# Two transformer blocks on one core: thin products of the RWKV mixer set between dense ones, VectorE's conditioning sums spread over more steps, filler products ahead of three waits

## The chip, the cores and the metric

One core of a Trainium2 chip runs the whole program, in one launch. The core has five engines with queues of their own: TensorE (PE in the profile, PEld its weight loads) for matrix products, VectorE (DVE), ScalarE (ACT), GpSimd (POOL) and SyncE (SP), which here only issues weight loads. The engines meet at semaphores: an instruction may wait until a semaphore has reached a count. TensorE writes its products to eight banks of PSUM, from which VectorE and ScalarE read. The metric is the time of one execution in microseconds of the device, the median of several runs. A lower time is better.

## What is computed

Two blocks follow each other on 256 tokens of width 1024, all in float32. The first is a hybrid mixer with a convolutional feed-forward part. The second takes a conditioning vector `c`, has two kinds of attention, and ends in a mixture of 32 experts. The reference, cut to what matters here:

```python
# first block
h = rms_norm(x, mix_norm_g); proj = h @ w_in
qa, ka, va, pb, qm = split(proj)
out_a = sliding_window_attention(qa, ka, va)       # 6 heads, window of 128
pb = token_shift(pb, mu)                           # p + mu * (prev - p)
r, k, v, wd, ad, gd = split(pb)                    # 3 x 384 columns, 32, 32, 64
w = -softplus(-(w0 + tanh(wd) @ w2)) - 0.5         # thin product, 32 rows
a = sigmoid(a0 + ad @ a2)                          # thin product, 32 rows
g = sigmoid(gd) @ g2                               # thin product, 64 rows
kk = normalised(k * k_k); k = k * (1 + (a - 1) * k_a)
y = rwkv7_scan(r, w, k, v, -kk, kk * a)            # 6 heads of 64
y = (group_norm(y) * ln_w + ln_b + sum(r * k * r_k) * v) * g
out_m = memory_attention(qm, mk, mv)               # 4 heads, 256 memory tokens
x = x + concat(out_a, y, out_m) @ w_out
x = x + (silu(gate) * val) @ w_down                # gate, val: causal conv of h @ w_up
# second block
mod = silu(c) @ w_ada + b_ada                      # 6 vectors of 1024
# attention and experts, scaled and shifted by mod
```

## The kernel before

Each engine has one program, written by hand, in the order in which its instructions are issued. The scan of the RWKV mixer is done in chunks of 128 tokens (`c` = 0, 1): products of the decayed queries and keys ("g"), triangular blocks of 64 ("d", "off"), five levels of doubling that invert them (first "t", then "u", each in two halves), a last pair ("t6", "u6"), and then the state and the outputs of both chunks ("st", "sa", "y", "rhs1", "tr"). `RKEYS` lists these in the order in which TensorE counts them up on `r_mm`, and `RB_` gives the PSUM banks of the early ones.

Ahead of that, TensorE projects the input in pairs of 128 columns: `rpair_pe(n)` for the RWKV columns (16 products of 128x256, eight for each half of the pair), `qpair_pe(n)` for queries and keys, `va_pe` and `vm_pe` for values. `lora_pe(z)` makes the thin products of decay, a and gate (z = 0, 1, 2), three each. `turn_pe` transposes v and the scaled keys for the scan, `bsum_pe` makes the sum in `bonus_ve`, and `vt_ve` takes the mean off v.

The scan and the two attentions run as a weave: `weave(lead, other)` takes one step of the scan's generator, then one step of the generator beside it, on each engine alike (`rwkv_pe` with `beside_pe`, and so on). The scan's steps 1 to 6 are "g", 7 to 10 "d", 11 "off", 12 "rhs0"; steps 13 to 32 are the five levels, four steps each; 33 and 34 are "t6", 35 and 36 "u6", and from 37 on the state and the outputs. Beside them run `qpair_pe(2)` and `qpair_pe(3)` (steps 1 to 8), then the norms' sums (`rq_pe`: products with two columns; `ksum_pe`, `kspread_pe`) and `vm_pe`, and from step 15 on the attention's steps g = 0 to 35. `unit1_at(g)` starts one of ten attention units at each third g.

The conditioning vectors are made on the side. `w_ada` comes in 12 pieces of 2 MB. VectorE's `ada_ve(i)` multiplies the eight 128x512 parts of a piece by their element of silu(c) and adds them up, one instruction for each part (L860, L864, L868); it yields after each. Piece 0 is done by GpSimd (`ada_gp`, L833 to L843). TensorE later sums the result over the partitions (`adasum_pe`). The pieces share three slots of weights, and SyncE issues the loads in one order: ada 1, 0, 2, 3, 4, 5, out 0, out 1, ada 6, ada 7, up 0 and so on. Each waits until its slot's last content is used: ada 1 for `va_pe`, ada 0 for `qpair_pe(2)`, ada 3 for GpSimd's last sum of piece 0, ada 5 for the last part of ada 2, out 0 for that of ada 3, out 1 for that of ada 4, ada 6 for that of ada 5, and up 0 for that of ada 6. `beside_ve` says at which step VectorE does which parts; `two` does two at once.

`rwkv_gp` clears the mask tiles `MK`, `Mrb`, `MBd` and fills `XZ` and `T1` with unit matrices; they lie where inputs of the scan lay before, so it waits for those to be used. `rwkv_ve` waits on `r_z` before it writes the first of them.

After the weave come the output projection (`wout_pe`), the feed-forward part and the second block, with its experts at the end, whose weights are 192 MB.

## Time and profile before

| | us |
|---|---|
| median of 3 runs | 1099.6 (1099.22 to 1101.18) |
| the profiled execution, its own time | 1100.53 |
| its span in the profile | 1098.7 |
| TensorE busy | 916.8 (83%) |
| VectorE busy | 540.7 (49%) |
| ScalarE busy | 347.0 (32%) |
| GpSimd busy | 78.7 (7%) |

The span is the time from the first to the last instruction in the trace. The profiled execution's own time is what was measured for that same execution, and it lies within the times of the runs. The busy times overlap, so they don't add up to the span. The profile also has the clock that TensorE was granted, as a share of its full 2.4 GHz: 1.00 is full and 0.50 is 1.2 GHz, and a stretch that has both shows a mean.

### The profile page before, as it was taken

The page shows a single profiled execution, that of the slowest core. Times are in us where ns is not written, and L with a number is a line of the kernel's source. Part 1 is how long each engine was busy: PE and PEld are TensorE (multiplying, and loading weights), DVE is VectorE, ACT ScalarE, POOL GpSimd, SP SyncE. Part 2 cuts the span into 40 slices and gives each one's busy share as a digit, 9 for nine tenths or more (in the row PEclk, how much of TensorE's full clock was granted, in tenths as well). Part 3 has the DMA queues.
Part 4 walks back from the last instruction along what each step waited for, and adds up shares of the span by engine and source line. Part 5 has one row for each costly group of instructions (what it writes and reads, how often), then busy time and mean ns, then how long its engine had stood idle before and what let it go on. Part 6 is the DMA issues. An engine that isn't in the chain of part 4 may idle for free.

```text
span 1098.7 us, 19063 instructions
## 1 busy us (share of the span) xinstructions
PE 916.8 (83%) x8306; PEld 706.2 (64%) x8306; DVE 540.7 (49%) x1004; ACT 347.0 (32%) x678; POOL 78.7 (7%) x113
## 2 busy tenths in 40 slices
PE   5998999999999999999999988665667665667665
PEld 5786777579999887998889965332434333334332
DVE  4446668756888865698866743121212121211121
ACT  3421144236776634555563341010101000000001
POOL 3102711000000000132001000000000000000000
PEclk9898999989999999999999999888888787988888
DMA  9342484474463565796445989999999999999994
GB/s 334 128 164 86 144 299 145 158 232 157 154 210 127 180 241 196 236 288 186 142 152 199 429 350 421 431 429 428 428 429 428 429 428 429 429 429 429 427 430 169
DMA packets 76089, 316.69 MB, mean 288 GB/s; under 512 B 3983, under 2 KB 27824, under 8 KB 63456
## 3 DMA queue, kind: packets, MB, share of 16 engines
q1 hardware_dynamic: 71236, 302.24, 70.0%
q0 software_dynamic: 4624, 13.14, 4.0%
q8 instruction: 67, 1.10, 0.4%
q14 instruction: 22, 0.18, 0.0%
q10 hardware_dynamic: 140, 0.04, 0.0%
HBM read 312.24 MB, written 1.06 MB: 285 GB/s over the span
## 4 chain that ended last, share of the span: by engine, by line
PE 52%; DMA 30%; DVE 9%; ACT 3%; issue 2%; POOL 2%; SPq 1%; DVEq 0%; ACTq 0%
PE ps L461 50%; DMA w<-in_w_up 19%; DMA w<-in_w_gate 6%; DVE sp L1787 2%; DMA w<-in_w_down 2%; DMA w<-in_w_ada 2%; DMA xmem<-in_mem 1%; POOL w L833 1%; POOL w L836 1%; DVE w L902 1%; DMA rot<-q 1%; PE ps L546 0%; DVE rot L2148 0%; DVE q L2149 0%; PE ps L2600 0%
## 5 line engine op out<-in xcount | busy, mean ns | idle before, releaser
L461 PE MATMUL ps<-w,xg 128*32 128x256 f32 x2048 | 159.8, 476 | 107.5 <-DMA w<-in_w_up 83.2
L461 PE MATMUL ps<-hb,sp 128*128 128x256 f32 x1824 | 226.6, 285 | 0.0
L461 PEld LDWEIGHTS ps<-hb,sp 128*128 128x128 f32 x1824 | 220.8, 190 | 3.9 <-issue 3.0
L461 PEld LDWEIGHTS ps<-w,xg 128*32 128x32 f32 x2048 | 86.2, 133 | 180.0 <-issue 156.1
L1787 DVE TENSOR_TENSOR sp<-w,sp 128x1024 fp32r<-128x1024 f32 x122 | 144.3, 1220 | 39.6 <-ACT sp L1778 39.6
L1778 ACT ACTIVATE sp<-w 128x1024 fp32r<-128x1024 f32 x122 | 122.2, 1051 | 45.5 <-PE ps L461 43.4
L2759 DVE TENSOR_TENSOR cst<-ps,cst 64x256 f32<-64x256 f32 x32 | 13.7, 428 | 227.9 <-ACT cst L2691 227.9
L2691 ACT ACTIVATE cst<-ps 64x256 f32<-64x256 f32 x32 | 12.1, 377 | 329.8 <-PE ps L461 329.8
L2774 DVE TENSOR_TENSOR ost<-ps,cst 32x256 f32<-32x256 f32 x120 | 50.5, 421 | 101.4 <-PE ps L461 98.6
L461 PE MATMUL ps<-w,hts 128*32 128x256 f32 x1024 | 63.4, 388 | 13.8 <-ACT hts L2695 11.4
L461 PE MATMUL ps<-ht,w 128*128 128x256 f32 x256 | 62.4, 403 | 1.2 <-DMA w<-in_w_in 1.2
L461 PE MATMUL ps<-sp,ab 128*128 128x512 f32 x264 | 61.7, 395 | 0.0
L461 PEld LDWEIGHTS ps<-ht,w 128*128 128x128 f32 x256 | 50.6, 201 | 12.5 <-issue 3.1
L461 PEld LDWEIGHTS ps<-sp,ab 128*128 128x128 f32 x264 | 49.6, 188 | 11.4
L461 PEld LDWEIGHTS ps<-w,hts 128*32 128x32 f32 x1024 | 30.5, 111 | 35.3 <-ACT hts L2695 15.6
L461 PEld LDWEIGHTS ps<-pl,x 128*128 128x128 f32 x256 | 30.2, 191 | 11.5 <-DVE cst L2759 5.9
L461 PE MATMUL ps<-pl,x 128*128 128x128 f32 x256 | 33.9, 284 | 4.3 <-DVE cst L2759 3.8
L461 PE MATMUL ps<-sp,hb 128*128 128x256 f32 x192 | 26.9, 295 | 3.8 <-DVE hb L1815 2.0
L864 DVE SCALAR_TENSOR_TENSOR acc<-w,cpad,acc 128x512 f32<-128x512 f32 x30 | 29.4, 980 | 0.5
L461 PE MATMUL ps<-ost,pwt 128*128 128x512 f32 (+1 forms) x64 | 28.9, 594 | 0.0
L461 PEld LDWEIGHTS ps<-sp,hb 128*128 128x128 f32 x192 | 24.6, 196 | 6.1 <-DVE hb L1815 2.3
L461 PE MATMUL ps<-w,cat 128*128 128x512 f32 x64 | 27.8, 592 | 0.0
(398 smaller groups left out, 1146.8 us busy)
## 6 DMA issues: line engine op xcount, KB each, us to landing
w<-in_w_down SPq DMA_DIRECT2D x36, 2048.0 KB, 35.7
w<-in_w_gate SPq DMA_DIRECT2D x32, 2048.0 KB, 28.0
w<-in_w_up SPq DMA_DIRECT2D x32, 2048.0 KB, 32.3
w<-in_w_in SPq DMA_DIRECT2D x14, 2048.0 KB, 10.3
w<-in_w_up SPq DMA_DIRECT2D x22, 1024.0 KB, 7.7
w<-in_w_ada SPq DMA_DIRECT2D x8, 2048.0 KB, 9.7
w<-in_w_out SPq DMA_DIRECT2D x4, 2048.0 KB, 9.0
w<-in_w_ada POOLq DMA_DIRECT2D x8, 768.0 KB, 5.5
```

The source lines that it names most:

```text
L461: return q.eng.matmul(o, l, r, start=start, stop=stop, skip_group_check=True)
L833: e.tensor_tensor(w[:, k, :], w[:, k, :], bc(cpv[:, k, 0:1], [128, 512]), MUL).then_inc(s["ada_k"], 1)
L836: e.tensor_tensor(w[:, k, :], w[:, k, :], w[:, k + 1, :], ADD).then_inc(s["ada_k"], 1)
L864: e.scalar_tensor_tensor(out=a, in0=w[:, k, :], scalar=cpv[:, k, 0:1], in1=a, op0=MUL, op1=ADD).then_inc(s["ada_d"], 1)
L902: q.eng.scalar_tensor_tensor(out=o, in0=w[:, k - a, :], scalar=cpv[:, k, 0:1], in1=o, op0=MUL, op1=ADD).then_inc(s["ada_d"], 1)
L1778: q.eng.activation(half_w(j)[0][:, ks, :], src[:, ks, :], ACT.Copy).then_inc(s["hi"], 1)
L1787: q.eng.tensor_tensor(w[1][:, ks, :], src[:, ks, :], w[0][:, ks, :].bitcast(F), SUB).then_inc(s["split"], 1)
L2691: e.activation(sgl[i], psum[4 + e_ % 2][0:64, 0:256], ACT.Silu).then_inc(s["m_sg"], 1)
L2759: e.tensor_tensor(hh[i], psum[4 + e_ % 2][64:128, 0:256], sgl[i], MUL).then_inc(s["m_hh"], 1)
L2774: e.tensor_tensor(ost[g % 2][r:r + 32, 256 * j:256 * j + 256], psum[7][32 * j:32 * j + 32, 0:256], gq2[32 * j:32 * j + 32, :], MUL).then_i ...
```

## The change

On TensorE, the 16 products of `rpair_pe(2)` are cut into eight steps of two, and each of the nine thin products of `lora_pe` is followed by one such step (eight of nine). `turn_pe` moves ahead of `va_pe`, and `bsum_pe` ahead of `qpair_pe(1)`. `rq_pe(1)` and `rq_pe(2)` move into `qpair_pe(3)`, and the first quarter of `vm_pe` goes ahead of `ksum_pe`. `pace` makes two products of 128x256 with the unit matrix, whose results nobody reads. It is called ahead of three waits: before "t6", and before each of the two transposes "tr".

On VectorE, `vt_ve` comes before `bonus_ve`. Piece ada 2 had its eight parts two at a time, ahead of the attention's steps; now four of them are done there, and all that is left of the pieces 2 to 5 is done one part a step, so g = 0 to 3 hold the end of ada 2, g = 4 to 11 ada 3, 12 to 19 ada 4 and 20 to 27 ada 5. Before, g = 0 to 7 held ada 3, and g = 16 to 23 ada 5. `rwkv_ve` now waits until `Mrb` is cleared, which is the sixth count of `r_z`.

On GpSimd, `MK`, `XZ` and `T1` are done as soon as the scan's inputs and the product in `bsum_ve` are there, and only `Mrb` and `MBd` wait for `vt_ve` and `bonus_ve`. ScalarE's order follows TensorE's.

```diff
@@ -460,6 +460,10 @@
+        def pace(q, b, n, cols=256):
+            for _ in range(n):
+                mm(q, psum[b][:, 0:cols], ident, cst[:, 0:cols])
+
         def mm3(q, o, l, r, start, stop):
@@ -582,16 +586,23 @@
-        def rpair_pe(q, n):
+        def rpair_steps(q, n):
             b = n % 3
...
                 q.wait_ge(*ch.tok)
-                t = proj_pe(q, psum[b][:, 256 * h:256 * h + 256], cols8(ch, 128 if c == 4 else 512), c0, hv)
-            t.then_inc(s["rp"], 1)
-            free[b] = [(s["rp_sb"], n + 1)]
+                for k in range(0, 8, 2):
+                    t = proj_pe(q, psum[b][:, 256 * h:256 * h + 256], cols8(ch, 128 if c == 4 else 512), c0, hv, (k, k + 1))
+                    if h == 1 and k == 6:
+                        t.then_inc(s["rp"], 1)
+                        free[b] = [(s["rp_sb"], n + 1)]
+                    yield
+
+        def rpair_pe(q, n):
+            for _ in rpair_steps(q, n):
+                pass
@@ -1071,14 +1082,15 @@
-        RKEYS = [("lo", p, i) for p in range(3) for i in range(3)] + [("kk", i) for i in range(3)] + [("bs", i) for i in range(3)]
-        RKEYS += [("vt", c) for c in range(2)] + [("bt", z) for z in range(2)]
+        RKEYS = [("lo", p, i) for p in range(3) for i in range(3)] + [("kk", i) for i in range(3)]
+        RKEYS += [("vt", c) for c in range(2)] + [("bt", z) for z in range(2)] + [("bs", i) for i in range(3)]
         RKEYS += [("g", c, i, z) for c in range(2) for i in range(3) for z in range(2)] + [("d", k) for k in range(4)] + [("off", z) for z in range(2)] + [("rhs0",)]
...
         RN = {k: n + 1 for n, k in enumerate(RKEYS)}
-        RB_ = {k: (4, 5, 6)[n % 3] for n, k in enumerate(RKEYS) if k[0] in ("lo", "kk", "bs", "vt", "bt")}
+        RB_ = {k: (4, 5, 6)[n % 3] for n, k in enumerate(RKEYS) if k[0] in ("lo", "kk")}
+        RB_.update({("vt", 0): 4, ("vt", 1): 5, ("bt", 0): 6, ("bt", 1): 7, ("bs", 0): 4, ("bs", 1): 5, ("bs", 2): 6})
         HSB = 7
@@ -1132,6 +1144,7 @@
                 free[b] = [(s["r_lo"], 3 * z + i + 1)]
+                yield
@@ -1290,15 +1303,16 @@
                 return e.tensor_copy(v(dst, n), bc(C["Ic"].unsqueeze(1), [128, n, 64]))
-            q.wait_ge(s["r_T"], 6)
-            q.wait_ge(s["r_bs"], 8)
             q.wait_ge(s["r_AR"], 8)
+            q.wait_ge(s["r_bs"], 2)
             e.memset(MK, 0.0).then_inc(s["r_z"], 1)
-            e.memset(Mrb, 0.0).then_inc(s["r_z"], 1)
-            e.memset(MBd, 0.0).then_inc(s["r_z"], 1)
             q.wait_ge(s["cst2"], 32)
...
             unit(T1, 12).then_inc(s["r_z"], 1)
+            q.wait_ge(s["r_T"], 6)
+            q.wait_ge(s["r_bs"], 8)
+            e.memset(Mrb, 0.0).then_inc(s["r_z"], 1)
+            e.memset(MBd, 0.0).then_inc(s["r_z"], 1)
             ada_gp(q)
@@ -1391,6 +1405,8 @@
                 b = take(q, 4 + c)
+                if c == 0:
+                    pace(q, 4, 2)
                 q.wait_ge(s["r_u"], 10)
@@ -1483,8 +1499,9 @@
             def turn(c, b):
+                take(q, b)
+                pace(q, b, 2)
                 q.wait_ge(s["r_yv"], 4 * c + 4)
-                take(q, b)
                 for i in range(3):
@@ -1590,7 +1607,7 @@
                 e.tensor_tensor(bsv[:, :, t], bsv[:, :, t], ggv[:, :, t], MUL).then_inc(s["r_n"], 1)
-            q.wait_ge(s["r_z"], 4)
+            q.wait_ge(s["r_z"], 6)
             for c in range(2):
@@ -1677,12 +1694,17 @@
             yield from qpair_pe(q, 2)
-            yield from qpair_pe(q, 3)
             rq_pe(q, 1)
-            rq_pe(q, 2)
+            for n, _ in enumerate(qpair_pe(q, 3)):
+                if n == 1:
+                    rq_pe(q, 2)
+                yield
+            values = vm_pe(q)
+            next(values, END)
+            yield
             ksum_pe(q)
             yield
-            yield from vm_pe(q)
+            yield from values
             kspread_pe(q)
@@ -1718,6 +1740,10 @@
             next(cond, END)
+
+        def in_turn(products):
+            for one in products:
+                yield from one
@@ -1730,16 +1756,15 @@
             for g in range(4):
-                if g < 3:
-                    two(second)
+                if g < 2:
+                    next(second, END)
                 yield
...
             yield
-            rest = [ada_ve(q, i) for i in range(3, NVEC)]
+            rest = in_turn([second] + [ada_ve(q, i) for i in range(3, NVEC)])
             for g in range(A1_STEPS):
                 attn_ve(q, g)
-                if g < 24:
-                    next(rest[g // 8], END)
+                next(rest, END)
                 yield
@@ -2918,8 +2943,8 @@
             lora_sc(q, 0)
+            lora_sc(q, 1)
             rpair_sc(q, 2)
-            lora_sc(q, 1)
             lora_sc(q, 2)
@@ -2928,9 +2953,9 @@
             band_sc(q)
+            bt_sc(q)
             va_sc(q)
             qpair_sc(q, 1)
-            bt_sc(q)
             weave(rwkv_sc(q), beside_sc(q))
@@ -2997,8 +3022,8 @@
             bsum_ve(q)
+            vt_ve(q)
             bonus_ve(q)
-            vt_ve(q)
             first = ada_ve(q, 1)
@@ -3091,10 +3116,12 @@
             bias_pe(q)
-            lora_pe(q, 0)
-            rpair_pe(q, 2)
-            lora_pe(q, 1)
-            lora_pe(q, 2)
+            third = rpair_steps(q, 2)
+            for z in range(3):
+                for _ in lora_pe(q, z):
+                    next(third, END)
+            for _ in third:
+                pass
             for _ in qpair_pe(q, 0):
@@ -3103,11 +3130,11 @@
             band_pe(q)
+            turn_pe(q)
             va_pe(q)
+            bsum_pe(q)
             for _ in qpair_pe(q, 1):
                 pass
-            bsum_pe(q)
-            turn_pe(q)
             weave(rwkv_pe(q), beside_pe(q))
```

TensorE's rows at the thin gate products (`lt,lora`) and `rpair_pe(2)` (`ht_100,w_50`), with the products of the next pair (`ht_100,w_49`) behind them. Before:

```order
L461 MATMUL ps<-cst,relb 6x384
L461 MATMUL ps<-lt,lora 128x256 x3
L461 MATMUL ps<-ht_100,w_50 128x256 x16
L461 MATMUL ps<-lt,lora 128x256 x6
L461 MATMUL ps<-ht_100,w_49 128x256 x16
```

and now, the end of the stretch below the dots:

```order
L461 MATMUL ps<-cst,relb 6x384
L461 MATMUL ps<-lt,lora 128x256
L461 MATMUL ps<-ht_100,w_50 128x256 x2
L461 MATMUL ps<-lt,lora 128x256
L461 MATMUL ps<-ht_100,w_50 128x256 x2
L461 MATMUL ps<-lt,lora 128x256
L461 MATMUL ps<-ht_100,w_50 128x256 x2
...
L461 MATMUL ps<-lt,lora 128x256
L461 MATMUL ps<-ht_100,w_50 128x256 x2
L461 MATMUL ps<-lt,lora 128x256
L461 MATMUL ps<-ht_100,w_49 128x256 x16
```

The thin products stood in a row of three and one of six, with 16 dense ones between; now two dense ones stand behind each thin one but the last.

TensorE's rows from the bias products (`swr`) to the first products of the weave (`ar,bk`). The transposes of `turn_pe` are `cst,sh` and `cst,bk`, `bsum_pe` is `cat,cst_64`, `va_pe` is `w_51,ht_100` and `qpair_pe(1)` is `ht_100,w_49`. Before:

```order
L461 MATMUL ps<-swr,cst_64 128x512 x3
L461 MATMUL ps<-w_51,ht_100 128x128 x16
L461 MATMUL ps<-ht_100,w_49 128x256 x16
L461 MATMUL ps<-cat,cst_64 128x256 x3
L1258 MATMUL ps<-cst,sh 128x128 x6
L1266 MATMUL ps<-cst,bk_89 128x128 x3
L1266 MATMUL ps<-cst,bk_90 128x128 x3
L461 MATMUL ps<-ar,bk_89 128x128 x2
L461 MATMUL ps<-ar,bk_90 128x256 x2
```

and now:

```order
L461 MATMUL ps<-swr,cst_64 128x512 x3
L1271 MATMUL ps<-cst,sh 128x128 x6
L1279 MATMUL ps<-cst,bk_89 128x128 x3
L1279 MATMUL ps<-cst,bk_90 128x128 x3
L461 MATMUL ps<-w_51,ht_100 128x128 x16
L461 MATMUL ps<-cat,cst_64 128x256 x3
L461 MATMUL ps<-ht_100,w_49 128x256 x16
L461 MATMUL ps<-ar,bk_89 128x128 x2
L461 MATMUL ps<-ar,bk_90 128x256 x2
```

The 12 transposes moved ahead of the values, and the sum ahead of the 16 products of `qpair_pe(1)`, which now stand right in front of the weave.

VectorE's rows from just before the attention's first steps. The parts of ada 2 write `acc_126` (from slot `w_51`), those of ada 3 `acc_127` (from `w_49`); `t_119` is the copy for "u", `small` and `pr` are the attention's. Before:

```order
L864 SCALAR_TENSOR_TENSOR acc_126<-w_51,cpad,acc_126 128x512 x5
L868 SCALAR_TENSOR_TENSOR acc_126<-w_51,cpad,acc_126 128x512
L1619 COPY_PREDICATED t_119<-cst_64,ps 128x384 x2
L809 TENSOR_TENSOR qk<-qk,ps 128x256 x3
L1023 TENSOR_REDUCE small<-ps 128x2
L1029 TENSOR_TENSOR small<-small,rk 128x2
L860 TENSOR_SCALAR acc_127<-w_49,cpad 128x512
L864 SCALAR_TENSOR_TENSOR acc_127<-w_49,cpad,acc_127 128x512
L1619 COPY_PREDICATED t_119<-cst_64,ps 128x384
```

and now:

```order
L875 SCALAR_TENSOR_TENSOR acc_126<-w_51,cpad,acc_126 128x512 x2
L1636 COPY_PREDICATED t_119<-cst_64,ps 128x384 x2
L820 TENSOR_TENSOR qk<-qk,ps 128x256 x3
L1034 TENSOR_REDUCE small<-ps 128x2
L1040 TENSOR_TENSOR small<-small,rk 128x2
L875 SCALAR_TENSOR_TENSOR acc_126<-w_51,cpad,acc_126 128x512 x2
L1636 COPY_PREDICATED t_119<-cst_64,ps 128x384
...
L1636 COPY_PREDICATED t_119<-cst_64,ps 128x384
L1034 TENSOR_REDUCE small<-ps 128x2
L1040 TENSOR_TENSOR small<-small,rk 128x2
L879 SCALAR_TENSOR_TENSOR acc_126<-w_51,cpad,acc_126 128x512
L871 TENSOR_SCALAR acc_127<-w_49,cpad 128x512
```

The first part of ada 3 stood right behind the first attention unit's maximum and ahead of the copy to `t_119` of level 2; now it comes behind the second unit's maximum and both copies of that level.

## Rows read from the trace of the kernel before

**Rows 1.** The page: the chain by line, and the experts' products.

```profile
PE ps L461 50%; DMA w<-in_w_up 19%; DMA w<-in_w_gate 6%; DVE sp L1787 2%; DMA w<-in_w_down 2%; DMA w<-in_w_ada 2%; DMA xmem<-in_mem 1%; POOL w L833 1%; POOL w L836 1%; DVE w L902 1%; DMA rot<-q 1%; PE ps L546 0%; DVE rot L2148 0%; DVE q L21
L461 PE MATMUL ps<-w,xg 128*32 128x256 f32 x2048 | 159.8, 476 | 107.5 <-DMA w<-in_w_up 83.2
```

**Rows 2.** Stretches: busy PE, PEld, DVE, ACT, POOL (count), clock, DMA share, GB/s.

```profile
32.00:44.00 12.00, 11.02 (x33) 8.18 (x33) 5.12 (x16) 1.45 (x4) 3.92 (x7) 0.72 0.38 124
88.00:92.50 4.50, 1.73 (x12) 1.25 (x12) 4.35 (x13) 1.02 (x3) 0.03 (x1) 0.96 0.02 7
88.00:100.00 12.00, 9.17 (x40) 6.36 (x41) 10.12 (x22) 1.02 (x3) 7.46 (x5) 0.72 0.01 4
144.00:152.00 8.00, 6.43 (x123) 5.53 (x124) 7.07 (x14) 3.42 (x8) 1.31 (x2) 0.79 1.05 386
200.00:206.00 6.00, 4.94 (x17) 2.58 (x18) 3.11 (x8) 0.97 (x3) 0.00 (x0) 0.72 0.27 59
```

**Rows 3.** Timeline, TensorE around the thin gate products.

```profile
33.92 1.94 PE L461 MATMUL ps<-lt,lora 32*128 32x256 f32 x4 [0.98 <-DVE par L480]
35.79 9.69 PE L461 MATMUL ps<-ht,w 128*128 128x256 f32 x32
45.41 3.05 PE L461 MATMUL ps<-lt,lora 32*128 32x256 f32 x12
```

**Rows 4.** Timeline, 79 to 94 us: end of projections, first woven steps.

```profile
79.61 7.07 PE L461 MATMUL ps<-ht,w 128*128 128x256 f32 x32
91.21 0.55 PE L1266 MATMUL ps<-cst,bk 128*128 128x128 f32 x3 [1.44 <-DVE vt L1280]
92.56 1.65 PE L461 MATMUL ps<-ar,bk 64*128 64x128 f32 x8 [0.81 <-DVE vt L1280]
```

**Rows 5.** Timeline, 114 to 135 us: GpSimd's conditioning vector.

```profile
114.70 8.02 POOL L833 TENSOR_TENSOR w<-w,cpad 128x512 f32<-128x512 f32 x8 [14.55 <-DMA w<-in_w_ada]
121.32 1.47 PE L461 MATMUL ps<-sq,cst 128*16 128x256 f32 x6 [1.03 <-ACT sq L648]
133.24 1.62 POOL L843 TENSOR_TENSOR acc<-w 128x512 f32<-128x512 f32 x1
```

**Rows 6.** Timeline, 143 to 162 us: VectorE's wait and three levels.

```profile
143.97 0.48 DVE L860 TENSOR_SCALAR acc<-w,cpad 128x512 f32<-128x512 f32 x1 [3.80 <-DMA w<-in_w_ada]
145.78 0.33 PE L461 MATMUL ps<-t,xz 64*64 64x64 f32 x4 [1.57 <-DVE t L1619]
153.94 0.74 DVE L864 SCALAR_TENSOR_TENSOR acc<-w,cpad,acc 128x512 f32<-128x512 f32 x1
154.46 0.33 PE L461 MATMUL ps<-t,xz 64*64 64x64 f32 x4
161.65 0.33 PE L461 MATMUL ps<-t,xz 64*64 64x64 f32 x4
```

**Rows 7.** Timeline, 173 to 203 us: the end of the woven stage.

```profile
173.74 0.88 PE L461 MATMUL ps<-xz,moff 64*64 64x64 f32 x12 [1.00 <-ACT xz L1535]
186.94 0.85 DVE L1636 TENSOR_SCALAR st<-ps,e,small 128x64 f32<-128x64 f32 x3
194.93 0.55 PE L1489 MATMUL ps<-cst,yn 128*128 128x128 f32 x3
201.06 0.67 PE L1489 MATMUL ps<-cst,yn 128*128 128x128 f32 x3 [1.07 <-DVE yn L1582]
202.71 2.98 PE L461 MATMUL ps<-acc,cst 128*128 128x512 f32 x4
```

**Rows 8.** Timeline after the stage: conditioning vector 6, the next norm.

```profile
206.34 0.48 DVE L860 TENSOR_SCALAR w<-w,cpad 128x512 f32<-128x512 f32 x1
221.99 0.75 DVE L534 TENSOR_SCALAR xn<-x,small 128x1024 f32<-128x1024 f32 x1 [0.27 <-ACT small L514]
226.13 1.04 PE L546 MATMUL ps<-cst,xn 128*128 128x128 f32 x8
```

**Rows 9.** SyncE's own waits, whole span: what releases weight loads.

```profile
SPq L2897 <- PE ps L461: 521.1, 42, 29.6
```

## The prediction

> **What bounds the kernel now.** I read the page first, then the granted clock in stretches of two microseconds, then the timeline wherever TensorE was idle or slow. The chain that ended last lies half on TensorE's products, and a fifth is waiting for the experts' weights [rows 1]. Those weights come at the end. SyncE starts nearly every load when TensorE or VectorE is done with a slot: its waits for TensorE alone come to 521.1 us [rows 9]. So no load goes by a time of its own, and if the stages ahead end earlier, the experts' stream begins and ends earlier by as much. The feed-forward part in between has its TensorE products back to back. I therefore expect what the first 205 us gain to be seen in full at the end, and the question is what they gain.
>
> Up to there TensorE is busy nearly all the time, so two things count: where it stands idle, and where its clock is granted at half (1.2 GHz) instead of full (2.4 GHz). In a stretch of length T with a mean clock c, TensorE loses (1 - c) x T if it has work throughout the slow part. Four places stand out [rows 2]: 12 us at 0.72 lose 3.4 us, another 12 us at 0.72 lose 3.4, 8 us at 0.79 lose 1.7, and 6 us at 0.72 lose 1.7. Ahead of each TensorE had short waits, in part among thin products. The first follows a wait of 0.98 us ahead of a thin gate product [rows 3]. The second follows three waits ahead of the weave, which make 4.5 - 1.73 = 2.8 us idle between 88 and 92.5 us [rows 2], two of them behind VectorE's `vt_ve` [rows 4]. The third follows a wait of 1.57 us for VectorE's copy of level 2, which stood in VectorE's queue behind a part of ada 3 that waited 3.80 us for its load [rows 6]. The fourth follows the two waits around the last transpose, one of 1.07 us [rows 7].
>
> **The change part by part.** (a) *Thin gate products.* The 16 dense products took 9.69 us at the slow clock [rows 3], against 7.07 for 16 of the same size at full clock [rows 4], so one is 0.44 us. Two of them (0.9 us) now stand in the wait of 0.98 us, so some 0.2 are left of it: 0.8 gained. With two thirds of the work dense from there on, I expect the clock to stay up: the row of twelve thin halves at 45.41 us took 3.05 us, 0.25 each, which is full clock [rows 3], so even thin products alone kept it for that long. That returns 3.4. The third decay product, for which VectorE's scan waits, comes at about the same time as before, since both slow products ahead of it get faster. Gain 4.2. If the clock falls all the same, 0.8.
>
> (b) *Ahead of the weave.* The 12 transposes now come right behind the bias products. VectorE's `vt_ve` then runs beside `va_pe`, and `bonus_ve` beside `qpair_pe(1)`, which is 7.07 us of dense work [rows 4], more than the 4.35 us for which VectorE was busy with both, and a little else, between 88 and 92.5 us [rows 2]. The four parts of ada 1 that follow in VectorE's queue wait for their load, which now starts after the transposes, up to 2 us later (TensorE was busy for 1.73 us in that stretch, mostly with them); it took under 10 us, as the load of ada 3 did (134.86 to 143.97 us, [rows 5, 6]), so they should be done when the first "g" products are. GpSimd's fills of `MK`, `XZ` and `T1` lie under the same work and are costed at nothing; without that cover they would hold up the first masks, and cost at most the 2.8 us idle of now. Of the 2.8 us idle I take 0.4 as left (a bank may be handed over late), and of the clock's 3.4 I take 3.3, because thin "g" products are not all bound by the clock. Gain 5.7; bounds 2.4 (clock falls anyway) and 6.2.
>
> (c) *Sums of the norms.* `ksum_pe` waited 1.03 us for ScalarE's squares [rows 5]. Now a quarter of `vm_pe` stands in between. The products with two columns are the same number, spread. Gain 1.0; bounds 0 and 1.0. VectorE's sum comes a step later; the next that needs it, `kspread_pe`, is four steps on.
>
> (d) *Parts of ada 2 to 5.* GpSimd starts piece 0 when its load lands after `qpair_pe(2)`, and ada 3 starts when GpSimd is done: 114.70 us, then 134.86, then 143.97 on VectorE [rows 5, 6]. That chain moves up by (a) and (b), 9.9 us, to 134.1. VectorE now comes to it behind level 2's copies and the second unit's maximum. The "u" products of level 2 would start at 145.78 - 9.9 - 1.0 (c) - 1.6 (the wait itself) = 133.3, and the part some 1.5 later, at 134.8: just after the landing. So the wait of 1.57 goes, and with it the fall of the clock: levels took 154.46 - 145.78 = 8.7 us with the slow part and 161.65 - 154.46 = 7.2 without [rows 6], 1.5 us. Gain 3.1. If the load is late by 1 or 2 us, VectorE stalls, but the next copy that TensorE wants is two steps of 1.8 us away; that costs 0 to 2. Late for it next are ada 5, out 0, out 1 and ada 6, each issued about four steps later than before. Ada 5 is issued at g = 3 and read at g = 20, 17 steps of 1.8 us on; out 0 and out 1 are read after the weave. Ada 6 is treated as a rival below. Four parts of 0.74 us [rows 6] come into g = 24 to 27. The first stands ahead of the copy of the state at 186.94 [rows 7], for which TensorE has other work to do in the meantime: I take 0.1, and 0.74 is the bound. The others lie where VectorE waits for ScalarE's root and exponentials.
>
> (e) *Filler products*, two of 0.44 us each time. Ahead of "t6" TensorE idled 1.00 us, so they fit; 0.1 for the hand-over. Ahead of the last transpose it idled 1.07 [rows 7]: they fit. Ahead of the first transpose the row shows no wait at all [rows 7], so they are 0.9 us on the path, and what follows (the state's second half, the square, the root, the last transpose) moves by it. With 0.1 for the state's copy: loss 1.1.
>
> (f) *Clock behind the last transpose.* The conditioning sums at 202.71 took 2.98 us for four [rows 7]. With the last wait filled, the clock should stay, which returns 1.7. This is the least sure term, since a wait for the attention's last unit stays ahead of it. If it falls, the gain of (f) is nothing.
>
> Sum: 4.2 + 5.7 + 1.0 + 3.1 - 1.1 + 1.7 = 14.6 us. From the profiled execution's own 1100.53 that is 1085.9. Its time was 0.9 above the median of the runs, against which the change is timed, so I give 1085.
>
> The Trainium skill (TensorE: Matmul & The Clock Gate, "Why this matters for your kernels") speaks against more than half of this: it lays a fall of the clock within a kernel to idle gaps longer than any that stand here. The trace disagrees: it fell behind gaps of 0.98 and 1.57 us. By that rule filling such gaps returns nothing but the gaps.
>
> **The rivals.** *The clock falls at one or two of the four places all the same*: each keeps its waits' gain and loses 3.4, 3.3, 1.5 or 1.7 us. For it speaks that waits ahead of the attention's products stay, and that the clock near the end fell on little more idle time than now remains. That gives 1087 to 1092, about 1089.5. *The clock doesn't follow from these waits at all*, and falls at other work instead: 0.8 + 2.4 + 1.0 + 1.6 - 1.1 = 4.7 us are left, 1095. Against it speaks that all four falls stand right behind waits. *Loads land too late* for ada 1, 3 or 6: 2 to 4 us, 1088. *The gain is not handed on*, because the experts' stream or a load ahead of it starts by something else: 1099. Against it speak [rows 9].
>
> *Slower*: ada 6's load. It started when ada 5 was done, just ahead of the state's copy at 186.94; now that is behind the last attention unit's maximum, some 2 us after the first "tr" of 194.93, at 197 [rows 7]. It takes 9 us, so it lands at 206, where VectorE wants it at 206.34 [rows 8]. Up 0's load follows ada 6's last part, and the norm follows the same queue: it was ready at 222.7 and TensorE took it at 226.13 [rows 8]. So lateness of up to 3.4 us costs nothing, and each one beyond costs one. To end slower than before it must be 14.6 + 3.4 = 18 us late. That would need VectorE to fall behind by 0.7 us at each of the 24 steps that hold parts. It has as many parts a step there as before, so I hold this for unlikely.
>
> **How the numbers follow.** Chances: forecast 0.55, clock falls at one or two places 0.25, late loads 0.04, clock unmoved 0.05, not handed on 0.06, slower 0.05. The forecast's own range is 1082 to 1088 (3 us either way: the clock may also fall or stay at places that I don't touch). The range of 8 in 10 takes in the second case: 1081.5 to 1093. The measurement tells 0.2% (2.2 us) from no change. Faster by more: 0.55 + 0.25 + 0.04 + 0.05 = 0.89. Within it: 0.06. Slower: 0.05.
>
> **What the profile after would show.** (a) The dense pair ends at about 43.8 us instead of 48.4, at a clock of 1.00. (b) The weave starts at about 85.6 instead of 92.56, with no idle time of 0.5 us ahead of it. (c) No wait ahead of `ksum_pe`. (d) No wait for a load ahead of ada 3, and "u" of level 2 at about 133. (e) The first "tr" 0.9 us behind its norm's end. (f) Four conditioning sums in 1.7 us. The forecast is wrong if the clock shows 0.50 in two or more stretches before 200 us, if VectorE waits over 2 us for ada 3 or 6, or if the first expert load comes less than 12 us earlier than before.

## The result, and the profile after

The changed kernel takes 1092.95 us (median of 11 runs, 1091.17 to 1096.7) against 1099.6 us before (1095.67 to 1105.38): a ratio of 0.9939, interval 0.992 to 0.9957, or 6.7 us less. The forecast was 14.6 us less. A second set, of 12 runs, gave 0.9947 (0.9929 to 0.9965). Ratios, here and below, leave out runs in a slower state, more than 1.5% above the fastest of their kernel; medians take every run.

The page of the changed kernel, its chain by line and the experts' products, answering [rows 1]:

```profile
PE ps L461 56%; DMA w<-in_w_up 18%; DMA w<-in_w_gate 6%; DMA w<-in_w_down 2%; DVE sp L1812 2%; DMA w<-in_w_in 1%; DMA rot<-q 1%; PE ps L550 0%; PE ps L2625 0%; DVE acc L875 0%; ACT sp L1803 0%; ACT hts L2720 0%; ACT sd L2125 0%; PE ps L982 0%; PE ps L2057 0%
L461 PE MATMUL ps<-w,xg 128*32 128x256 f32 x2048 | 158.8, 474 | 108.0 <-DMA w<-in_w_up 84.9
```

Its stretches, answering [rows 2] (columns: busy us of PE, PEld, DVE, ACT and POOL with counts, granted clock, DMA share, GB/s):

```profile
32.00:44.00 12.00, 12.00 (x48) 7.56 (x47) 5.14 (x16) 4.18 (x8) 3.92 (x7) 1.00 0.14 38
88.00:100.00 12.00, 12.00 (x67) 9.10 (x65) 8.35 (x19) 1.33 (x3) 2.05 (x2) 1.00 0.17 64
144.00:152.00 8.00, 7.52 (x171) 6.25 (x168) 6.08 (x12) 3.73 (x12) 1.06 (x3) 1.00 0.84 307
192.00:198.00 6.00, 5.32 (x27) 3.73 (x27) 3.76 (x12) 3.01 (x6) 0.00 (x0) 0.72 0.98 346
230.00:242.00 12.00, 12.00 (x65) 12.00 (x65) 6.07 (x10) 3.20 (x5) 0.14 (x2) 0.57 1.00 325
```

Three of the four slow places are at 1.00. The fourth, at the last transpose, is as slow as before. The last row is a place that the change doesn't touch, the one-column products of the conditioning vectors: it loses 12 x 0.43 = 5.2 us, and its counterpart in this execution of before was this:

```profile
238.00:246.00 8.00, 8.00 (x45) 8.00 (x44) 5.23 (x9) 3.12 (x4) 0.14 (x2) 0.57 1.10 350
```

Its 8 us at 0.57 lose 3.4. TensorE's timeline after the change, the thin gate products with their dense steps and then the level and transpose places (answers to [rows 3, 6, 7]):

```profile
36.03 0.69 PE L461 MATMUL ps<-lt,lora 32*128 32x256 f32 x2
36.65 1.13 PE L461 MATMUL ps<-ht,w 128*128 128x256 f32 x4
37.71 0.69 PE L461 MATMUL ps<-lt,lora 32*128 32x256 f32 x2
50.14 7.17 PE L461 MATMUL ps<-ht,w 128*128 128x256 f32 x32
120.75 1.47 PE L461 MATMUL ps<-sq,cst 128*16 128x256 f32 x6
140.04 0.33 PE L461 MATMUL ps<-t,xz 64*64 64x64 f32 x4
166.07 1.13 PE L461 MATMUL ps<-cst 128*128 128x256 f32 x4
167.13 0.91 PE L461 MATMUL ps<-xz,moff 64*64 64x64 f32 x12
197.19 1.99 PE L461 MATMUL ps<-acc,cst 128*128 128x512 f32 x4
```

A thin product and its dense step take 37.71 - 36.03 = 1.68 us, though the parts cost 0.51 and 0.88 in [rows 3, 4] when each stands among its own kind (3.05 us for six thin products, 7.07 for eight dense steps). Nothing waits at 120.75, 140.04 or 167.13.

**A profile is one execution.** A second and a third profiled execution of the kernel before, and a second of the changed one, were taken. The table has the time between landmarks that every trace has: the first thin gate product, the first head-sum product of 16 rows (`cat,cst`), the first value product (`w,ht`), the first g product (`ar,bk`), the first masked product (`vt,mk`), the attention's spread (`rs,cst`), its first unit's product with the values (`pt,vm`), the state product (`vt,kt`), the second of the four additions of the output projection (219.47 before), the copy of the modulation (241.28), the first load of an expert (595.95), the end. Each entry is the difference of two starts in the timeline, as 55.49 - 32.25 = 23.24.

| from, to | before, three executions | after, two | forecast gain |
|---|---|---|---|
| start, thin gate | 32.25, 34.33, 32.87 | 36.03, 36.25 | 0 |
| thin gate, head sums | 23.24, 21.60, 19.91 | 21.21, 21.21 | 4.2 |
| head sums, values | 20.55, 22.24, 22.23 | 21.86, 21.86 | 0 |
| values, g | 16.52, 16.51, 16.52 | 14.40, 14.40 | 2.4 |
| g, masked | 36.17, 36.33, 37.99 | 31.84, 31.85 | 3.3 + 1.0 |
| masked, `pt,vm` | 22.22, 18.37, 19.09 | 18.38, 18.37 | 3.1 |
| `pt,vm`, addition | 68.52, 69.21, (86.67) | 69.22, 68.82 | 1.7 - 1.1 |
| addition, modulation | 21.81, 21.36, 23.65 | 23.30, 23.07 | 0 |
| modulation, expert | 354.67, 355.04, 354.45 | 355.52, 355.81 | 0 |
| expert, end | 502.75, 501.21, 502.52 | 503.04, 502.76 | 0 |

From the thin gate to the addition the changed kernel is 9.0 us ahead of the first two executions' mean ((187.22 + 184.26)/2 - (176.91 + 176.51)/2); it gives back 1.6 at the one-column products, 0.8 up to the experts and 0.9 behind them, which leaves 5.7, against 6.7 in the medians. The entry in brackets, of a fall of almost 50 us, is left out of the means. The start is taken as chance, since the code ahead is the same: changed kernels reached the thin products between 32.90 and 36.25 us (15 executions, mean 34.6), the kernel before between 32.25 and 34.33. Why their means lie 1.4 us apart was not settled.

Two entries need care. The twelve transposes of `turn_pe` (77.79 to 79.10 us, 1.3 us) stood between the values and the g products and now stand ahead of the values. So 1.3 of the 2.1 us gained from the values to the g products only moved into the stretch ahead, and the waits there gained 0.8. The stretch ahead hides this, because in two of the three executions of before the clock fell in it for 1.7 us. No wait stands at that fall; here it is in the second execution of before, where the 16 dense products take 8.86 us in place of 7.17:

```profile
64.43 0.95 PE L461 MATMUL ps<-cst,sq 128*128 128x2 f32 x8
65.31 1.56 PE L461 MATMUL ps<-rs,cst 16*128 16x256 f32 x6
66.80 8.86 PE L461 MATMUL ps<-ht,w 128*128 128x256 f32 x32
```

It came in 7 of the 15 executions of the changed kernel and its variants too, and in neither of the two in the table. The stretches behind the addition also vary between executions: in those fifteen, 21.75 to 24.05 us from the addition to the modulation and 352.50 to 356.15 from there to the expert. A difference of 1 or 2 us in these rows can't be told from chance.

### The profile page after: what moved, and what is told of

The parts are those of the page before. It is cut to its first block, busy times and chain, and to the rows that moved or that the text cites. A ratio compares the mean times of both kernels' runs of the same rounds, so it can differ in the third digit from the quotient of the medians.

```text
span 1094.8 us, 19087 instructions
## 1 busy us (share of the span) xinstructions
PE 916.7 (84%) x8318; PEld 706.3 (65%) x8318; DVE 540.0 (49%) x1004; ACT 346.5 (32%) x678; POOL 76.4 (7%) x113
## 4 chain that ended last, share of the span: by engine, by line
PE 58%; DMA 27%; DVE 8%; ACT 3%; issue 2%; SPq 0%; POOL 0%; DVEq 0%; ACTq 0%
PE ps L461 56%; DMA w<-in_w_up 18%; DMA w<-in_w_gate 6%; DMA w<-in_w_down 2%; DVE sp L1812 2%; DMA w<-in_w_in 1%; DMA rot<-q 1%; PE ps L550 0%; PE ps L2625 0%; DVE acc L875 0%; ACT sp L1803 0%; ACT hts L2720 0%; ACT sd L2125 0%; PE ps L982 0%; PE ps L2057 0%
## 5 line engine op out<-in xcount | busy, mean ns | idle before, releaser
L875 DVE SCALAR_TENSOR_TENSOR acc<-w,cpad,acc 128x512 f32<-128x512 f32 x30 | 25.4, 848 | 0.4
```

The source lines that it names most:

```text
L875: e.scalar_tensor_tensor(out=a, in0=w[:, k, :], scalar=cpv[:, k, 0:1], in1=a, op0=MUL, op1=ADD).then_inc(s["ada_d"], 1)
```

## Experiments

Each edit is made to the changed kernel unless it says otherwise. Ratios are to the kernel before, on the same chip.

**1. The changed kernel again.** 

> The changed kernel once more, nothing edited. In its profiled execution the first projection began at 16.25 us and took 10.19 us, against 14.96 and 7.14 us before the change, although no line ahead of it differs; and its one-column products at 231 to 241 us ran at a granted 0.50 for about 10 us, against about 6.5 us before. If both are chance of one execution, a second trace shows the first projection near 7.1 us again and the time lies at 1091 to 1094 us. If they belong to the changed program, the second trace shows both again.

1095.07 us, 0.9947 (0.9929 to 0.9965). The slow start (10.19 us for 32 products) and the long slow stretch at 230 to 242 us were both there again. A later trace of the same code ahead had the first in 7.15 us, after the same kind of wait. These are the first projection in the changed kernel and in fills_held (experiment 3):

```profile
16.25 10.19 PE L461 MATMUL ps<-ht,w 128*128 128x256 f32 x32 [2.22 <-DMA w<-in_w_in]
```

```profile
16.16 7.15 PE L461 MATMUL ps<-ht,w 128*128 128x256 f32 x32 [2.32 <-DMA w<-in_w_in]
```

A wait of 2.22 us brought the clock down and one of 2.32 did not. In all eighteen executions the first projection took 7.14 to 10.19 us, and the slow stretch of the one-column products was shorter in some changed kernels (21.75 us from the addition to the modulation in throwaway_level_only, against 23.30 and 23.07 here) and as long in the third execution of before (23.65). So both are chance, although two traces in a row showed them, and the wait alone doesn't decide.

**2, 3. GpSimd's fill beside `vt_ve`.** In the changed kernel's timeline, VectorE, GpSimd and TensorE:

```profile
80.68 2.66 POOL L1308 MEMSET mk<- 128x3072 f32 x1 [36.77 <-DVE cat L1247]
81.05 2.31 DVE L1291 TENSOR_SCALAR rk<-rk 128x6 f32<-128x6 f32 x1
83.39 0.56 DVE L1293 TENSOR_TENSOR vt<-ps,rk 128x384 f32<-128x384 f32 x1
84.10 0.67 PE L461 MATMUL ps<-cat,cst 128*128 128x256 f32 x2 [1.26 <-DVE vt L1293]
85.53 1.13 PE L461 MATMUL ps<-cat,cst 128*128 128x256 f32 x4 [0.76 <-DVE vt L1293]
```

A product of 128x6 takes 2.31 us and ends with the memset (81.05 + 2.31 = 83.36, 80.68 + 2.66 = 83.34).

```diff
# scale_folded
-e.tensor_scalar(m, m, -1.0 / 64, None, MUL).then_inc(s["r_T"], 1)
-e.tensor_tensor(VT.., b, bc(m..), ADD).then_inc(s["r_T"], 1)
+e.scalar_tensor_tensor(out=VT.., in0=bc(m..), scalar=-1.0 / 64, in1=b, op0=MUL, op1=ADD).then_inc(s["r_T"], 2)
# fills_held
 q.wait_ge(s["r_bs"], 2)
+q.wait_ge(s["r_T"], 6)
 e.memset(MK, 0.0).then_inc(s["r_z"], 1)
```

> The changed kernel with the scaling of the means by -1/64 (the 128x6 product on VectorE, 2.31 us in the changed kernel's trace beside a memset of GpSimd, 0.17 us before the change) folded into the addition behind it, so that VectorE issues no such product. If the product was held up by GpSimd's fill, both waits of TensorE at the turned band go (1.26 and 0.76 us) and the time falls by 1.5 to 2.3 us. If VectorE is slowed by something else there (its reads of the PSUM), the addition takes the delay over and nothing changes.

> The changed kernel with GpSimd's first fill held back until VectorE has written both parts of vt. If GpSimd's fill is what held VectorE up, the 128x6 product takes 0.17 us again, TensorE's waits of 1.26 and 0.76 us go and the time falls by 1.5 to 2.3 us; the five fills (7.1 us together in the changed kernel's trace) would end near 91.5, ahead of the first masked copy at 94.6. If they end later than that, the first g steps wait for them and 1 to 2 us come back.

scale_folded: 1091.58 us, 0.9947 (0.9921 to 0.9974); fills_held: 1088.39 us, 0.9905 (0.9879 to 0.9932). From the values to the first g product they take 11.87 and 12.00 us in place of 14.40, so both take 2.4 to 2.5 us out at this place. In fills_held's timeline:

```profile
79.61 0.17 DVE L1291 TENSOR_SCALAR rk<-rk 128x6 f32<-128x6 f32 x1
81.79 2.66 POOL L1309 MEMSET mk<- 128x3072 f32 x1 [41.02 <-DVE vt L1293]
81.23 1.59 PE L461 MATMUL ps<-cat,cst 128*128 128x256 f32 x6
83.86 3.08 DVE L1263 TENSOR_SCALAR cat<-cat,par 128x256 f32<-128x256 f32 x3
89.66 0.93 PE L461 MATMUL ps<-ar,bk 64*128 64x128 f32 x8
```

The scaling takes 0.17 us and TensorE has no wait. The block hits the next VectorE scalar product instead (3.08 us for three of L1263 beside the fills, 0.87 before them in the changed kernel), where nobody waits for it. The Trainium skill (SBUF — State Buffer, "SBUF: two separate sides") says that VectorE in some modes and GpSimd take one pair of ports as an exclusive lock. These rows agree: the product ends when the memset does, and the additions that write `vt` and read the PSUM take 0.56 us each with GpSimd at work and without. scale_folded's median gained less: four of its twelve runs lay at 1097 to 1100 us, and one at 1230.29, which was not looked into. The profiled one of the four has the clock at 0.50 from 181 to 198 us, behind a wait of 0.45 us in the state products. It had the throw-away products at level 6 and ahead of the transposes, so they don't keep this shorter fall away.

**4, 5. Thin products.** thin_in_threes has three thin products and then three dense steps; thin_as_before has the old order.

```diff
 for z in range(3):
     for _ in lora_pe(q, z):
-        next(third, END)
+        pass
+    for _ in range(3):
+        next(third, END)      # thin_in_threes; thin_as_before runs all of third after z == 0
```

> The changed kernel with the nine thin gate products in three groups of three, each followed by three steps of the dense pair, in place of one and one. In the changed kernel's trace a thin product and its dense step take 1.69 us where the parts cost 0.45 and 0.90 us, so each of nine changes from thin to dense and back costs about 0.33 us. If the changes cost this, three of them cost 1.0 us in place of 3.0 and the time falls by about 2 us. If the thin product is dear by itself, the stretch stays at 14.1 us. If three thin products behind one another bring the granted clock down, as in [rows 2], the stretch is 1 to 3 us longer.

> The changed kernel with the nine thin gate products where they stood before the change (three, then the dense pair, then six). From the first thin product to the head sums this took 23.24 and 21.60 us in two executions of the kernel before and 21.21 to 21.22 in six of changed kernels. If the interleaving is worth what the first of the two shows, the stretch is about 23.2 us and the time 2 us up; if the clock's fall there is as short as in the second, the stretch is 21.6 and the time within 0.5 us of the changed kernel.

thin_in_threes: 1093.9 us, 0.9968 (0.9939 to 0.9997). Its timeline:

```profile
35.47 2.00 PE L461 MATMUL ps<-lt,lora 32*128 32x256 f32 x4 [0.98 <-DVE par L484]
37.40 5.31 PE L461 MATMUL ps<-ht,w 128*128 128x256 f32 x12
42.64 1.56 PE L461 MATMUL ps<-lt,lora 32*128 32x256 f32 x6
44.13 2.86 PE L461 MATMUL ps<-ht,w 128*128 128x256 f32 x12
```

The first three bring back the wait of 0.98 us and half clock (stretch 23.43 us). Behind them, at full clock, three and three take 46.91 - 42.64 = 4.27 us, against 5.06 one by one: fewer changes between the two shapes save 0.8 us a set. The expectation's first and third readings hold, one for each part. thin_as_before: 1094.58 us, 0.9971 (0.9953 to 0.9989), stretch 21.58, as its second reading says; its ratio is 2.6 to 3.5 us above the changed kernel's two, with intervals that overlap. And the third execution of the kernel before shows the wait without the fall:

```profile
34.54 1.13 PE L461 MATMUL ps<-lt,lora 32*128 32x256 f32 x4 [0.98 <-DVE par L480]
35.60 7.17 PE L461 MATMUL ps<-ht,w 128*128 128x256 f32 x32
```

There the old order took 19.91 us, 1.3 less than the interleaving. Its products alone took 45.68 - 32.87 - 0.98 = 11.83 us up to the next pair, the interleaved ones 50.14 - 36.03 = 14.11: the changes of shape cost 2.3 us, more than the wait of 0.98 that they fill.

The same wait stood in all three executions of before. With the two variants here it stood in five, and the clock fell behind it in four (3.3, 1.7, 0, 3.3 and 1.7 us lost). In the thirteen executions in which dense steps filled it, the clock fell in none.

**6. Turned band, bonus sums and fills as before** (the hunks on `RKEYS`, `rwkv_gp`, `turn_pe`, `bsum_pe`, `bt_sc`, `vt_ve` undone). 

> The changed kernel with the turned band, the bonus sums and GpSimd's fills where they stood before the change. In two executions of the kernel before, the way from the 128x128 value products to the first g product and on to the first masked products took 16.52 and 36.17, 16.51 and 36.33 us, in the changed kernel 14.40 and 31.84. If this part works as built, both come back apart from 1.3 us of the second that ksum_as_before has shown to belong to the squares: 2.1 and 3.0 us, 5 us in all and about 1098 us. If the clock only falls elsewhere in its place, the time rises by less than 2 us.

1095.3 us, 0.9973 (0.9955 to 0.9991). The two stretches took 16.53 and 33.49 us, 2.1 + 1.6 = 3.8 us more, 1.3 less than expected: the fall behind the g products was shorter (0.72, 0.50 and 0.93 at 94 to 100 us). Of the 3.8, 1.3 are the transposes that moved back between the two landmarks, so this part is worth 2.5 us here. By the ratios it is 2.9 to 3.7, with intervals that overlap. A fall behind the g products stands in all four executions with the old order, and in none of the fourteen with the new one.

**7. Squares as before** (`ksum_pe` ahead of `vm_pe`, both root products behind the fourth pair). 

> The changed kernel with the two-column products of squares and the product behind them where they stood before the change. The wait of 1.03 us in [rows 5] comes back, and the time rises by 1.0 us. If the wait is made up for by the shorter run of thin products (1.50 us in one piece before, 1.05 and 0.50 in two), it rises by less than 0.5 us; if the wait brings the clock down, by 2 us or more.

1093.36 us, 0.9951 (0.993 to 0.9971); g to masked took 33.14 us in place of 31.84, so 1.3 at its place, and 0.4 to 1.3 by the ratios. The clock did not fall behind its wait here (1.00 at 116 to 126 us); in the second and third executions of before it did (0.61 and 0.53 at 122 to 126, 0.50 at 120 to 126).

**8. VectorE's conditioning products as before.** 

> The changed kernel with VectorE's conditioning products laid over the steps as before the change. If the spread is worth its 3.1 us (1.6 of waits for VectorE, 1.5 of the clock at 144 to 152), this is about 3 us slower and shows TensorE's waits of [rows 6] and the clock under 1.0 near 140 us. If only the rest of the change took the waits away, the time stays within 1 us.

1094.37 us, 0.9961 (0.9941 to 0.9981). TensorE's waits came back, and masked to `pt,vm` took 21.84 us in place of 18.38:

```profile
133.74 0.48 PE L461 MATMUL ps<-t,xz 64*64 64x64 f32 x4 [1.62 <-DVE t L1636]
141.95 0.33 PE L461 MATMUL ps<-t,xz 64*64 64x64 f32 x4 [0.49 <-DVE t L1636]
```

3.5 us at its place, of which the ratios show 1.5 to 2.4, with intervals that overlap. In the kernel before, the stall is there in one execution of three. VectorE's first part of ada 3, in the second execution of before:

```profile
142.79 0.49 DVE L860 TENSOR_SCALAR acc<-w,cpad 128x512 f32<-128x512 f32 x1 [0.34 <-DMA w<-in_w_ada]
```

0.34 us of wait, not the 3.80 of [rows 6]. The third showed none.

**9 to 13. Throw-away products.** The first three edits: none at all (twice), only those ahead of level 6 (`t6`), only those in `turn`. The fifth: none, with the fills held.

```diff
-                if c == 0:
-                    pace(q, 4, 2)        # ahead of level 6
...
-                pace(q, b, 2)            # in turn(c, b)
```

> The changed kernel without the three sets of throw-away products. By my account they cost 1.1 us and the drop of the clock behind the last transposition comes with them or without them (0.77, 0.50 and 0.88 at 192 to 198 us in the changed kernel), so that this runs 0 to 1.1 us faster. If they do hold the clock at the state copy or at the first transposition, it falls there without them and 1 to 3 us are lost.

> The changed kernel without throw-away products once more, since its runs fell in two groups, four at 1093 to 1096 us and eight at 1108 to 1114 us with a clock of 0.915 to 0.921, where no other changed kernel on the same chip had one over 1098. If the throw-away products guard against that slower group, it comes back here in several runs of twelve and in no other kernel of this call. If it was a disturbance in time, all runs lie near 1093 us.

> The changed kernel with throw-away products only ahead of level 6, none ahead of the two transpositions. If those at the transpositions keep the kernel out of the slower group (1108 to 1114 us), the group is back in about 8 runs of 12. If those at level 6 do, all runs lie at 1091 to 1097 us.

> The changed kernel with throw-away products only ahead of the two transpositions. If those guard against the slower group, all runs lie at 1091 to 1097 us; if the ones at level 6 do, about 8 of 12 runs lie at 1108 to 1114 us. If both are needed, both kernels of this pair show the group.

> GpSimd's fills held back (1088.4 us with throw-away products) and no throw-away products. Everything behind the turned band then runs 2.4 us earlier. If the slower group comes from the missing products as such, it is there again at 1103 to 1109 us in about 8 runs of 12; if it needs the one timing that the two kernels without them had, all runs lie near 1088 to 1090 us.

| kernel | median us | runs | runs at 1104 to 1120 us |
|---|---|---|---|
| no_throwaway | 1109.85 | 12 | 8 |
| no_throwaway_2 | 1108.36 | 12 | 8 |
| throwaway_turns_only | 1093.8 | 12 | 4 |
| held_no_throwaway | 1096.86 | 12 | 5 |
| throwaway_level_only | 1094.32 | 7 | 0 |

The kernels with the products at level 6 had no run in that group, in 113; the nearest were three of thin_in_threes at 1101 to 1104, which were not looked into. The ones without had 25 in 48; the kernel before had 5 in 124 (1115 to 1123, as its others are later too). Three single runs lie far outside, at 1230.29 (scale_folded), 2184.0 (after_again) and 2181.8 us (throwaway_turns_only), and stay unexplained. held_no_throwaway's profiled execution fell in the group. Its stretches:

```profile
156.00:164.00 8.00, 7.81 (x182) 6.35 (x177) 7.03 (x17) 4.94 (x18) 0.51 (x1) 1.00 0.73 263
164.00:172.00 8.00, 7.20 (x63) 6.14 (x64) 7.03 (x16) 3.13 (x11) 2.40 (x3) 0.64 0.07 7
172.00:180.00 8.00, 8.00 (x46) 7.11 (x45) 3.50 (x9) 2.14 (x8) 0.00 (x0) 0.50 0.67 257
204.00:212.00 8.00, 6.56 (x28) 4.25 (x28) 3.63 (x10) 3.02 (x6) 0.00 (x0) 0.50 0.70 256
212.00:220.00 8.00, 8.00 (x17) 3.42 (x16) 6.28 (x9) 0.00 (x0) 0.00 (x0) 0.87 0.74 261
```

The clock falls at level 6 and stays at 0.50 for almost 50 us, until the dense 512-column products of the output. What stands ahead of the fall, and the same place in throwaway_turns_only:

```profile
164.80 0.88 PE L461 MATMUL ps<-xz,moff 64*64 64x64 f32 x12 [0.99 <-ACT xz L1550]
166.03 1.34 PE L461 MATMUL ps<-xz,moff 64*64 64x64 f32 x12
```

```profile
168.08 0.88 PE L461 MATMUL ps<-xz,moff 64*64 64x64 f32 x12 [1.00 <-ACT xz L1550]
169.31 0.91 PE L461 MATMUL ps<-xz,moff 64*64 64x64 f32 x12
```

The same wait and the same products: in one execution they slow down from 0.91 to 1.34 us and stay so, in the other not. The third execution of before (1117.7 us) fell at its level 6 as well, behind a wait of 1.00, and stood at 0.50 to about 222 us. Two of the seven profiled executions with the unfilled wait fell there. So it's the products at level 6 that keep the kernel out of this; a timing 2.4 us earlier is no help (5 of 12). Those in `turn` do not keep it out alone. That they aren't needed beside the others rests on the seven runs of throwaway_level_only. And why the changed kernel without them falls in about half its runs, and the kernel before, with the same wait, in 5 of 124, was not settled. The medians do not tell whether those in `turn` are worth anything.

**14, 15. The kernel before again.** 

> The kernel before the change once more, nothing edited. Its profiled execution started the first projection at 14.96 us and did it in 7.14 us; five executions of changed kernels started it between 15.66 and 16.46 us and took 7.15 to 10.19 us over it, with the same instructions ahead. If that is the spread of single executions, this trace shows a start after 15.5 us or a projection over 8 us in one case of two or more, and the lead of the changed kernel has to be counted from the first thin product on. If it belongs to the changed program, this trace shows 14.96 and 7.14 us again.

> The kernel before the change, a third profiled execution. If the late conditioning load is the rule, VectorE waits for it until after 143.5 us and TensorE waits for VectorE behind it by over 1 us, as in [rows 6]; if it is the exception, the stretch from the head sums' product of 16 rows to the first product of pt with vm is 11.6 us, as in the second execution, and not 15.45.

1098.0 and 1117.7 us. The first started its projection at 15.91 us and took 8.83, the second 15.43 and 7.14: the spread of single executions. Masked to `pt,vm` is in the table. The second one's own expectation compares from the spread on: 12.32 us, near the exception.

**16. A better version: fills held, thin products mixed.** The first three thin products alternate with dense steps, the other six go in threes.

```diff
+    if z == 0: next(third, END)       # inside the loop over lora_pe
+if z:
+    for _ in range(3): next(third, END)
```

> The version with GpSimd's fills held back, and the thin gate products one by one with dense steps in the first three, three by three in the other six, where no wait stands ahead of them. By thin_in_threes a group of three and three takes 4.42 us in place of 5.07, so the first thin product to the head sums takes 19.9 in place of 21.2 us, and the time is 1087 us if fills_held holds its 1088.4. If the three thin ones bring the granted clock down without a wait, the stretch is over 21.2 us.

1089.56 us, 0.9916 (0.989 to 0.9941). The stretch to the head sums took 19.65 us, 1.6 less than one by one, at full clock throughout. The time is 2.6 us above the 1087 expected, and the ratio doesn't tell it from fills_held (0.9905). By the ratios both beat the kernel before by 9 to 10 us and the changed one by 2.5 to 4.6; they have 6 and 5 runs.

## Why the prediction was wrong

That the kernel gets faster, the signs of most steps and the rule that what comes off ahead of the experts is seen at the end were right (from the first expert load on, all traces take 501 to 503 us). The gain was less than half. By its steps:

- **(a) 4.2 forecast, 0.4 measured** (mean of 23.24, 21.60 and 19.91, less 21.21). This is the step that failed most, in two ways. "That returns 3.4": the clock did stay up, but its fall was read from one execution, and came out at 3.3, 1.7 and 0 us in three, behind the same wait: 1.7 in the mean. And "two of them (0.9 us) now stand in the wait": the interleaving was costed as free, but the changes of shape cost some 0.3 us a pair, 2.3 us more in all than the old order's. So 1.0 + 1.7 - 2.3 = 0.4.
- **(b) 5.7 forecast, 3.1 measured; (c) 1.0 forecast, 2.7 measured.** From the values to the masked products the gain is 53.35 - 46.24 = 7.1 us (53.35 is the mean before), less the 1.3 of the transposes that only moved. Of (b), the waits gave 0.8 in place of 2.4. The sentence "GpSimd's fills … lie under the same work and are costed at nothing" failed: they blocked the scaling in `vt_ve`, on which the path stood, and 2.4 us came off when they were held back. The clock gave 2.3 in place of 3.3: the fall at 92 to 100 us was there in all three executions of before, but it lost 3.4, 1.7 and 1.7 us. At (c) the wait of 1.0 was right, and a fall behind it, not in the traced execution and not in the forecast, lost 0, 1.7 and 3.4 us (118 to 128 us). So the sum came out near only by luck, with two errors of opposite sign.
- **(d) 3.1 forecast, 1.5 measured** (mean 19.89 less 18.38). The mechanism was right and is worth 3.5 when the load is late (experiment 8), but it is late in one execution of three.
- **(e) and (f) +0.6 forecast, -0.2 measured.** The clock behind the last transpose fell as before (1.7 not gained). A wait of 0.68 us for VectorE's `pr` is left ahead of it; whether that is the reason was not tested. The products ahead of "t6" were priced as a cost only ("so they fit; 0.1 for the hand-over"). What they do is keep a fall of nearly 50 us away, 16 us in half the runs without them. That isn't a gain over the kernel before, which had it in 5 runs of 124.
- **Places that the change doesn't touch**: 1.1 us gained from the head sums to the values (21.67 + 1.3 - 21.86, with the transposes counted on both sides), 0.9 lost at the one-column products, 0.9 up to the experts and 0.7 behind them. These are draws of two and three executions, as the ranges under the table show. The forecast had said "the clock may also fall or stay at places that I don't touch", with 3 us either way.

0.4 + 5.8 + 1.5 - 0.2 + 1.1 - 0.9 - 0.9 - 0.7 = 6.1 us, against 6.7 in the medians.

Of the forecast's own signs of being wrong one came: the first expert load starts 4.2 us earlier (591.76 in place of 595.95), not 12. Of the rivals, "the clock falls at one or two of the four places all the same" is nearest in number (0.25, 1087 to 1092, and 1092.95 came), but that is mostly luck: only one of the four places kept its fall, worth 1.7 us, and the rest is missing for other reasons. "The clock doesn't follow from these waits at all" is out for three of them: with the old order and its waits it fell in four of five executions at the thin gate products, in four of four ahead of the weave and in both that had the long wait at level 2; with the new order in none of thirteen, fourteen and fourteen. What of the new order does it, the waits gone or the dense products beside them, isn't told apart: ten of these executions had waits of 1.26 and 0.76 us ahead of the weave, and no fall. The rule of the Trainium skill (TensorE: Matmul & The Clock Gate, "Why this matters for your kernels"), by which it takes longer gaps than these, is again not what the traces show: the clock fell behind 0.99 us. But my reading, that such a gap brings it down, was too simple. Behind 0.98, 0.99 and 2.3 us it fell in some executions and not in others, and at 66.80 us it fell behind no gap at all. Late loads and the slower case did not come: VectorE waited 3.29 us for ada 1 (at 91.86 us) with no wait of TensorE behind it, and no wait for ada 6 stands in the changed kernel.

## What to carry to other kernels

A clock fall or a late load in one trace is one draw: before its price goes into a sum, look for it in a second and third execution of the same kernel, and weigh it by how often it comes. When an engine's work is moved beside another's, ask what the two share; GpSimd's memset is not free beside VectorE's scalar products on the path. When products of different shapes are set between each other to fill a wait, price the changes of shape against the wait: in threes they cost less than one by one. Two throw-away products in a wait may bring nothing in most runs and still keep the kernel out of a fall that lasts through a whole stage of thin products, so count runs, not only their median.

## What the runs showed of the hardware

- The same wait (0.98 to 1.00 us) was followed by no fall, one of 3 to 7 us, or one of almost 50, with the same instructions; a wait of 2.2 to 2.3 us by none or one of up to 6. Behind the 128x2 and the 16-row products (64.43 to 66.80 us in the rows above) the clock fell with no wait at all, in 9 of 18 executions. A fall among dense 256-column products ended within some 7 us; two among the thin products of level 6 lasted into the dense 512-column products. The one of scale_folded (181 to 198 us) ended just ahead of those, behind four throw-away products of 256 columns.
- A 128x6 scalar product of VectorE in SBUF took 2.31 us beside GpSimd's memset and 0.17 without it.
- Products of 32 or 64 rows between products of 128 rows cost some 0.3 us a change of shape and back: 1.68 us for a pair whose parts take 0.50 and 0.89 among their own kind (2.98 us from start to start for six, 7.10 for eight).
